# Attention scores of an even and an odd head issued together, in the two row halves of the array

## The diff under test

The loop issues scores only in even steps, and then for units i and i + 1. For each group it issues the product of the even head, in the lower 64 rows of the array, and then that of the odd head, in the upper 64 rows; they write to different banks, as before. The even step waits for `sc` of unit i - 1; before, step i waited for `sc` of unit i - 2. The signals `S{i}` and `S{i + 1}` come in the even step. The products, their shapes and their banks are the same.

```diff
@@ order of TensorE's signals
-       ([f"S{i}"] if i < 16 else []) + ([f"gt{i // 2}"] if i < 16 and i % 2 else [])
+       ([f"S{i}", f"S{i + 1}"] if i < 16 and i % 2 == 0 else []) + ([f"gt{i // 2}"] if i < 16 and i % 2 else [])
@@ TensorE's attention loop
                     if i < 16:
-                        qt, h = UNITS[i]
-                        if i >= 2:
-                            pe.wait_ge(dve_done, D(f"sc{i - 2}"))
-                        for g in range(GROUPS):
-                            hh = g * AH + h
-                            rows = slice((hh % 2) * HD, (hh % 2 + 1) * HD)
+                        if i % 2 == 0:
+                            if i >= 2:
+                                pe.wait_ge(dve_done, D(f"sc{i - 1}"))
+                            qt, h = UNITS[i]
                             nk = (qt + 1) * P
-                            b = 4 + 2 * (i % 2) + g // 2
-                            mm = pe.matmul(bank[:, b, (g % 2) * TOK:(g % 2) * TOK + nk],
-                                           qk[rows, hh // 2, qt * P:(qt + 1) * P], qk[rows, 12 + hh // 2, 0:nk],
-                                           start=True, stop=True)
-                        ended(f"S{i}", mm)
+                            for g in range(GROUPS):
+                                for u in range(2):
+                                    hh = g * AH + h + u
+                                    rows = slice((hh % 2) * HD, (hh % 2 + 1) * HD)
+                                    b = 4 + 2 * u + g // 2
+                                    mm = pe.matmul(bank[:, b, (g % 2) * TOK:(g % 2) * TOK + nk],
+                                                   qk[rows, hh // 2, qt * P:(qt + 1) * P], qk[rows, 12 + hh // 2, 0:nk],
+                                                   start=True, stop=True)
+                                    if g == GROUPS - 1:
+                                        ended(f"S{i + u}", mm)
```

## The computation

```
# per group g of 3, head h of 8 (head size E = 64); q, k after rotary
s = einsum('qe,ke->qk', q[g, h], k[g, h]) * E ** -0.5
s = where(mask[g], s, -1e30)
p = exp(s - max(s));  l = sum(p);  o = (p @ v[g, h]) / l
# then the three groups are merged per head by their softmax denominators
```

## Where the time went without the edit

| | before |
|---|---|
| time, median of 3 (lowest to highest) | 1617.63 us (1617.62 to 1618.48) |
| the profiled execution: time, span | 1618.43 us, 1616.6 us |
| granted TensorE clock, mean | 0.986 |
| TensorE busy | 1482.9 us (92%) |
| VectorE busy | 551.8 us (34%) |
| ScalarE busy | 515.7 us (32%) |
| DMA, mean rate | 317 GB/s |
| attention loop, first layer | about 211 to 302 us of the span |
| expert stage, first layer | about 359 to 810 us of the span |

### Its profile

How to read it: one execution, slowest core, us unless ns; L and a number is a source line. 1 busy time by engine, 2 the same in 40 slices (tenths; PEclk the granted TensorE clock), 3 DMA queues, 4 the chain that set the end, 5 groups by cost and what they waited for, 6 DMA issues and landing times.

```text
span 1616.6 us, 22933 instructions
## 1 busy us (share of the span) xinstructions
PE 1482.9 (92%) x9278; PEld 823.1 (51%) x9278; DVE 551.8 (34%) x714; ACT 515.7 (32%) x608; POOL 2.3 (0%) x7
## 2 busy tenths in 40 slices
PE   5999999989999989889679999999999999898895
PEld 4678678853343333323266785887533344333331
DVE  5639755650110111011165486556401110111002
ACT  6558777430001000000074586774300001000000
POOL 0000000000000000000000000000000000000000
PEclk8999999999999999999979999999999999999998
DMA  9624642888999999999937156448699999999994
GB/s 304 219 105 165 223 143 98 321 329 338 427 428 425 429 428 428 427 427 427 406 120 260 58 205 219 145 149 323 246 425 427 427 427 428 429 427 427 427 428 187
DMA packets 88050, 512.55 MB, mean 317 GB/s; under 512 B 13136, under 2 KB 13264, under 8 KB 63104
## 3 DMA queue, kind: packets, MB, share of 16 engines
q1 hardware_dynamic: 87360, 508.88, 78.0%
q10 hardware_dynamic: 576, 2.10, 0.3%
HBM read 509.92 MB, written 1.05 MB: 316 GB/s over the span
## 4 chain that ended last, share of the span: by engine, by line
PE 66%; DMA 21%; DVE 4%; issue 4%; ACT 3%; SPq 1%; DVEq 0%; ACTq 0%
PE bank L924 27%; PE bank L623 18%; DMA ring<-in_w_e_gate 10%; PE bank L639 9%; DMA ring<-in_w_e_down 6%; DMA area<-in_w_e_gate 5%; PE bank L911 3%; PE bank L594 2%; PE bank L885 2%; PE bank L790 2%; PE bank L819 1%; DVE ring L441 1%; PE bank L721 1%; DMA ring<-in_w_in 0%; ACT ring L1003 0%
## 5 line engine op out<-in xcount | busy, mean ns | idle before, releaser
L924 PE MATMUL bank<-ring,area 128*64 128x512 f32 x1952 | 432.9, 595 | 38.4 <-DMA ring<-in_w_e_down 16.1
L623 PE MATMUL bank<-xT,ring 128*128 128x256 f16 x2688 | 305.3, 275 | 8.6 <-ACT xacc L1097 3.1
L924 PEld LDWEIGHTS bank<-ring,area 128*64 128x64 f32 x1952 | 137.4, 137 | 311.1 <-issue 253.0
L623 PEld LDWEIGHTS bank<-xT,ring 128*128 128x128 f16 x2688 | 262.3, 99 | 50.9 <-issue 5.1
L441 DVE SCALAR_TENSOR_TENSOR ring<-ring 128x4096 f16<-128x4096 f32 x48 | 212.3, 4423 | 87.6 <-ACT ring L1003 87.5
L1003 ACT ACTIVATE ring<-ring 128x4096 f16<-128x4096 f32 x48 | 173.4, 3613 | 25.3 <-PE bank L623 21.2
L1623 DVE TENSOR_TENSOR area<-bank,area 128x512 f32<-128x512 f32 x32 | 22.1, 692 | 464.2 <-PE bank L924 464.2
L924 PE MATMUL bank<-area 128*64 128x512 f32 x736 | 164.9, 595 | 15.3 <-DMA area<-in_w_e_up 5.0
L1609 DVE TENSOR_TENSOR x_nat<-x_nat,bank 128x512 f32<-128x512 f32 x64 | 41.4, 682 | 263.3 <-PE bank L911 263.3
L924 PEld LDWEIGHTS bank<-area 128*64 128x64 f32 x736 | 52.2, 137 | 118.5 <-issue 96.0
L1180 ACT ACTIVATE area<-bank 128x512 f32<-128x512 f32 x32 | 19.1, 597 | 274.2 <-PE bank L594 274.2
(11 more groups left out here) (183 smaller groups left out, 1004.8 us busy)
## 6 DMA issues: line engine op xcount, KB each, us to landing
ring<-in_w_e_down SPq DMA_DIRECT2D x42, 2048.0 KB, 32.8
ring<-in_w_e_gate SPq DMA_DIRECT2D x40, 2048.0 KB, 33.2
ring<-in_w_e_up SPq DMA_DIRECT2D x40, 2048.0 KB, 32.2
ring<-in_w_in SPq DMA_DIRECT2D x38, 2048.0 KB, 8.0
area<-in_w_e_gate SPq DMA_DIRECT2D x18, 2048.0 KB, 31.3
area<-in_w_e_up SPq DMA_DIRECT2D x14, 2048.0 KB, 24.8
area<-in_w_e_down SPq DMA_DIRECT2D x14, 2048.0 KB, 36.9
spare<-in_w_e_up SPq DMA_DIRECT2D x10, 2048.0 KB, 37.1
```

The source lines that it names most:

```text
L623: mm = pe.matmul(bank[:, b, half * TOK:(half + 1) * TOK], w[:, wi, k, col:col + P], rhs[:, k, xi, :], start=(k == 0 and n == 0), stop=(k = ...
L924: mm = pe.matmul(bank[n * SLOTS:(n + 1) * SLOTS, b, :], lhs(k), weights(c, kk)[:, n * 512:(n + 1) * 512], start=(k == 0), stop=(k == KT - 1))
```

## Measured

About level: a run takes 0.45% less time than it did.

| | before | changed |
|---|---|---|
| time, median of 5 | 1617.63 us (1617.59 to 1618.54) | 1611.14 us (1609.28 to 1611.76) |
| ratio, 95% interval | | 0.9955 (0.994 to 0.997) |
| profiled execution: time, span | 1618.43, 1616.6 us | 1609.56, 1607.8 us |
| TensorE busy | 1482.9 us | 1468.8 us |
| granted TensorE clock, mean | 0.986 | 0.983 |

The change makes the kernel 6.5 us faster. The profiled execution of the changed kernel took 1.6 us less than the median, and 1.57 us of its distance to the profile before lies in the chain's first 192 projection passes, while the clock rises for the first time (24.03 us before, 22.46 us in this execution, and values between them in the profiles of the experiments); the code of those passes is the same in all of these kernels, so this is taken as spread between executions and not as an effect of the change.

A forecast was written before the change was run, and what follows sets the result against it. TensorE was taken to set the attention loop's pace, except where ScalarE's chain does; 3 x 0.75 + 2 x 1.3 = 4.85 us a layer, 9.7 us for both, gave 1617.6 - 9.7 = 1608 us, range 1604.5 to 1614.

The forecast's parts named there:

- the overlap of the two row halves: Attention scores: lower and upper 64 rows work at once, so a pair costs about what one unit does.
- the column halves of the expert passes: Evidence for overlap: expert passes of 512 columns take 0.217 us each, less than a 256-column score pass, 0.248 us.
- five stretches of eight: Attention loop: ScalarE's chain fixes units 3 to 5, 7 to 9, 11 to 13; five stretches gain 4.85 us per layer.
- the free stretches: Attention-loop stretches not fixed by ScalarE's chain: 0.75 or 1.3 us saved per pair, allowing for non-overlapping start and end.
- a shorter TensorE only waits longer: In the three stretches ScalarE's chain fixes, less TensorE work only lengthens its waits, 1.55 and 0.39 us before.
- The maxima that the even step now waits for: Attention loop: scores issued a unit early meet no new wait, as VectorE's maxima are done over 1.5 us ahead.
- The end moved with attention: Expert stage: weight transfers start when attention frees buffers, queues have room (0.81), so stream and end move with attention.
- The strongest way to a slower kernel: Array drains at every switch of half: 0.05 us for each of 96 score products, 4.8 us, 1622 us; slower: 0.04.

## Looking back

### Why the prediction was right, and where it missed

The changed kernel took 1611.14 us in place of 1617.63. The forecast was 1608 us with a range of 1604.5 to 1614, so the direction and the range held, and the gain was a third smaller than forecast: 6.5 us for 9.7.

**The main cause is the overlap of the two row halves, and it is shown.** A product of an even head uses rows 0 to 63 of the array and one of an odd head rows 64 to 127; the prediction took them to run side by side when they alternate. Six score passes on 64 rows took 0.86 us (128 keys) and 1.49 us (256 keys); the twelve of a pair take 0.87 and 1.50 us. With the same pairing, but all three products of the even head first, then one small product on all 128 rows, which keeps the heads from overlapping, and then the three of the odd head, the kernel took 1617.39 us beside 1617.28 (ratio 1.0002, 0.9993 to 1.0012), no gain that the medians resolve. Its attention loop was 0.55 us a layer shorter, though five of the added products, of 0.12 us each, stood in it where TensorE sets the pace. By these numbers an estimated 1.15 us of the 5.90 us that the alternating order gains a layer with the clock held, a fifth, comes from issuing the odd head a step early and not from the overlap. The prediction had taken the overlap from the column halves of the expert passes, where 512 columns came every 0.217 us, and said that no row of its own showed two row halves at once; the step held. The trace of the kernel before does have such a row. The products that add an expert's result to the tokens (kernel before, L911) alternate between the row halves and between banks:

```profile
418.08 3.70 PE L911 MATMUL bank<-area 64*128 64x512 f32 x16
```

In the chain these 16 passes take 3.63 us, 0.227 us for 512 columns on 64 rows, less than the 0.248 us of a score pass of 256 columns. So the overlap of the same row halves, in float32, could be read before the change was made. The Trainium skill ("TensorEngine Tiling (Array Packing)", "Key Properties") says that tiles work independently, loads and products both; the trace agrees.

**Only five stretches of eight count.** The prediction said that ScalarE's chain of a 3.6 us weight split, the gate evictions and the exponential fixes the time from the transposes of unit 3 to those of 5, from 7 to 9 and from 11 to 13. In the first layer the first took 9.98 us in both kernels and the second 10.85 and 10.84 us; the third, 11.82 us before, took 11.81 once products whose results nobody reads were placed in TensorE's waits, which held the clock at 1.00. (In the second layer the first took 11.64 us, with a fall of the clock, and 9.98 with the clock held.) With that split cut to an eighth in both kernels the same change was worth 19.3 us (1609.12 to 1589.84). Of 10.0 us saved in the loop of the first layer, 5.90 are left with the full split and the clock held; so some four tenths of the saved TensorE time are absorbed there.

**The size of the saving in the free stretches was set too low.** It was taken as 0.75 and 1.3 us a pair, as if the start and the end of a pair did not overlap, 4.85 us a layer. A pair has no such remainder, and in addition gate passes with no scores ahead take 2.62 us in the chain and not 2.73. The stretches gave 0.8 to 0.96 and 1.58 us, and the loop with a held clock is 5.90 us shorter (83.78 to 77.88). The count of five was right, though not every gain lies where the prediction had it: the last stretch, from the transposes of unit 13 to those of 15, gains by losing its scores to the stretch before.

**The step that failed is "a shorter TensorE only waits longer".** The prediction put the longer wait of TensorE on ScalarE at no cost. The waits grew from 1.55 to 2.51 us and from below 0.5 to 1.9 and 2.0 us, and behind them the granted clock fell from 2.4 to 1.2 GHz: a gate product of 24 passes took 4.30 or 4.46 us in place of 2.79, three times in the profiled execution, never in the kernel before. The mean clock of the loop was 0.98 and 0.96 where it had been 1.00. With products whose results nobody reads in those waits the clock stayed at 1.00 in the loop and the kernel took 1605.94 us, 11.7 us less than before, where twice the 5.90 us of the loop are 11.8. Without them it took 5.2 us more; the falls in the profiled execution account for 3.8 of these, and how many the others had isn't known. The prediction's 9.7 us lay between 11.7 and 6.5 because a gain that was set too low and a cost that was left out went against each other. That its total came within 3.2 us of the measured time is in part luck.

**The rest held.** The maxima that the even step now waits for made TensorE wait nowhere in the loop. The end moved with attention: from the start of the first layer's expert stage to the second layer's scores it took 649.66 us before and 649.75 after. In the second layer 0.7 of 9.55 us were given back in the expert stage. The strongest way to a slower kernel, a drain of the array at every switch of half at 0.05 us each, did not come about: passes of 128 columns in alternating halves came every 72 ns, half of the 143 ns of one half alone.

### What to carry to other kernels

Products on 64 rows are worth interleaving with products on the other 64, in different banks: the second half was free here. Look first whether the trace of the kernel before already has products that alternate between row halves. Before counting the gain, cut the loop at a fixed point of each step and ask which engine's chain sets each stretch; where another engine does, the saving turns into a wait. And price that wait: where it grows to about 2 us, look at the granted clock behind it, and if it falls, fill the wait with unread products or shorten the chain of the other engine (here a 3.6 us split in one piece).

### What was not expected of the hardware

- Two groups of passes on different row halves overlap even when one group stands wholly ahead of the other: three products and then three took 1.19 us in place of 1.72 (128 keys), and 2.03 in place of 2.98 (256 keys). One product of 32 columns on all rows between them ended that, 1.85 us.
- Idle times of 1.9 to 2.5 us were followed by a fall of the clock in some cases and not in others: the wait of 2.51 us was followed by 2.79 us for the gate product in the first layer and by 4.46 us in the second. In the kernel with three products of the even head and then three of the odd, waits of 2.19 us were followed by 4.46 and 4.10 us, and waits of 1.34 and 1.46 us by no slow product. After waits of up to 1.55 us, in the kernel before, none was slow either. Adding 89 products a layer made the kernel 5.2 us faster.
